# First adaLN part and first four projection units in quarters of the features, with fillers and the filter's transform at other places

## The chip, the cores and the metric

The kernel runs on one core of one Trainium2 chip. The metric is the device time of one execution in microseconds (us); lower is better. Everything is in float32 apart from a few small bf16 masks, and nearly all of the time goes to products on TensorE (PE in the rows). The other engines are VectorE (DVE), ScalarE (ACT), GpSimd (POOL) and SyncE (SP). SP issues the loads of the weights on one DMA queue, GpSimd those of constants, parameters and caches on another.

## The reference, cut to what matters

Two groups of 128 tokens (context and latent) pass through two layers with the same structure:

```python
mod = silu(cond) @ w_ada + b_ada                 # six parts of 1024: shift, scale, gate, twice
h = rms_norm(x, norm1) * (1 + sc1) + sh1         # 1024 features
parts = h @ w_in                                 # projection; its first columns are the Hyena branch
uc = short_conv(parts_hy, conv_w)                # x0, x1, v
filt = hyena_filter(...)                         # sin(z @ f_w1), sin(.. @ f_w2), @ f_w3, * decay, / sum(abs)
yb = x0 * irfft(rfft(v * x1) * rfft(filt))       # long convolution
...                                              # differential attention, retention, gates
x = x + g1 * (merged @ w_out)
x = x + g2 * moe(rms_norm(x, norm2) * (1 + sc2) + sh2)   # 16 experts, all weights are loaded
```

## The kernel before

All engines run programs written out by hand, each in order, tied by semaphores. Features lie on the 128 partitions (8 tiles of features, `KT = 8`), the 256 tokens on the free axis. A projection unit `u` is one weight piece of 1024 KB (1024 features by 256 columns): 16 products of 256 columns, two for each tile of features, into PSUM bank `u % 4`. ScalarE and VectorE empty that bank before unit `u + 4` may take it.

The opening of layer 0 differs from the rest. There is no earlier work to hide the norm and the modulation behind, so the program interleaves them:

- `norm_sum(0)` (L931) sums the squares that ScalarE made of x (`squares`), VectorE and ScalarE make the inverse root (`norm_mean`, `norm_root`, `norm_inverse`), and `norm_scale` multiplies the 8 tiles.
- `ada(0, 0, ..)` and `ada(0, 1, ..)` (L871) make shift and scale for features 0 to 511 and 512 to 1023. A half is 4 weight pieces; the conditioning vector is the stationary operand (32 columns wide), and four column groups of PE work side by side. `mod_rows` copies the sums out on ScalarE, `ada_turn` (L883) transposes them, `mod_add` adds the bias on VectorE, `norm_shift` applies them on ScalarE (context) and VectorE (latent).
- `first_units_of_first` (L958, in `proj_part`) runs units 0 to 3 with the first half of the features, then with the second. Their weights come in two transfers of 512 KB each.
- `spin(6, 16)` (L859) is filler: 16 products of ones that nobody reads.
- `filter_step(0, 0..4)` makes the Hyena filter: steps 0 and 1 the small hidden layers (L895, L900), step 2 the taps (L909), step 3 the sum of their absolute values (L915), step 4 the transform of the filter, 6 products of 512 columns (L922, L923). Step 2 waits for constants and parameters that GpSimd loads with `pool.dma_start(par..)` (L786) and `pool.dma_start(cst..)` (L788). GpSimd issues these two only once the last pieces of the opening's adaLN weights have landed (the wait at L779).

VectorE's program behind the opening is one sequence: `taps_decay` (needs step 2 and the constants), the short convolution of unit 0, that of unit 1, `taps_scale` (needs step 3; step 4 waits for it), the conditioning row `cond_wide`, the convolutions of units 2 and 3, `decay_tables` (for the retention), then `make_parts` chunks, which make the remaining adaLN parts (L1903, two operations of 1024 columns a chunk), between the convolutions of units 4 and 5, and last z = v * x1. PE's `z_transpose(layer, 0)` (L1009) stands behind unit 7 in PE's program and waits for z. ScalarE's sequence there is: first step of the convolution of unit 0 (`conv_mid`, L1579), `taps_abs` (L1497), the tanh for `cond_wide` (L1585), then `conv_mid` of unit 1 and so on; the three copies of the transformed filter (L1590) and its part of `decay_tables` stand behind unit 3.

Each SP transfer waits, in order, for its ring slot, and the chunks of `mod_weights` stand between the weight pieces in SP's queue; the first of them waits for `cond_wide`.

## Time and profile before

| | |
|---|---|
| median of 3 runs | 1124.31 us (1124.25 to 1126.82) |
| the profiled execution's own time | 1125.91 us |
| its span in the trace | 1124.1 us |
| busy in the span: PE / weight load / DVE / ACT / POOL | 96% / 68% / 48% / 19% / 4% |
| first matmul of the opening's norm | 6.94 us |
| first product of unit 0 | 23.58 us |
| unit 4 begins (behind the filter's transform) | 68.5 us |
| z_transpose(0, 0) | 96.12 us |

The span is 1.8 us shorter than the execution's own time. Times in the rows count from the span's start. A PE product in float32 is two MATMUL instructions in the trace, so a unit of 16 products is x32 there. The granted clock of PE (PEclk) is given in tenths or hundredths of full speed, 1.00 for 2.4 GHz and 0.50 for 1.2 GHz.

### The profile page before, as it was taken

How to read it: one execution, taken by the hardware profiler on the slowest of the kernel's cores; microseconds unless marked ns; L12 is line 12 of the kernel's file. 1: busy time of each engine (PE TensorE's matmuls, PEld its weight loads, DVE VectorE, ACT ScalarE, POOL GpSimd, SP SyncE). 2: the span in 40 equal slices, each digit the busy share in tenths (PEclk: the TensorE clock that was granted, in tenths of full speed). 3: DMA queues.
4: the chain of work that ended last, by engine and by line, in shares of the span. 5: the costliest groups of instructions: out<-in, count | busy, mean ns of one | idle time of the engine just before them, and what ended most of it. 6: DMA issues, size and time to landing. Idle time of an engine off the chain costs nothing.

```text
span 1124.1 us, 15636 instructions
## 1 busy us (share of the span) xinstructions
PE 1084.1 (96%) x6000; PEld 766.9 (68%) x6000; DVE 537.3 (48%) x1175; ACT 210.3 (19%) x446; POOL 41.4 (4%) x84
## 2 busy tenths in 40 slices
PE   6999999999999999999899999999999999999995
PEld 5778888888887445454358888888888854454433
DVE  2378887677855411121063887656643461111103
ACT  3341012232012100111033311132310310000001
POOL 0001110000000000000000112000000000000000
PEclk9999999999999999999999999999999999999999
DMA  9757865675598899999985397466457889999993
GB/s 379 306 208 278 310 252 211 257 300 201 204 415 341 341 422 421 421 420 420 419 341 206 134 345 270 164 267 262 173 220 257 327 355 405 421 421 421 419 421 147
DMA packets 58383, 351.38 MB, mean 313 GB/s; under 512 B 7248, under 2 KB 7424, under 8 KB 23232
## 3 DMA queue, kind: packets, MB, share of 16 engines
q1 hardware_dynamic: 54144, 337.75, 75.5%
q0 software_dynamic: 4160, 12.58, 3.0%
q8 instruction: 50, 0.82, 0.3%
q14 instruction: 29, 0.24, 0.1%
HBM read 346.08 MB, written 2.65 MB: 310 GB/s over the span
## 4 chain that ended last, share of the span: by engine, by line
PE 87%; DMA 6%; DVE 3%; ACT 2%; issue 1%; SPq 0%; DVEq 0%; ACTq 0%
PE bank L947 27%; PE bank L1263 16%; PE bank L1133 7%; PE bank L1290 7%; PE bank L942 5%; PE bank L1154 5%; PE bank L1246 4%; DMA lent<-in_experts 4%; PE bank L1311 3%; PE bank L958 3%; DMA ring<-in_experts 2%; PE bank L931 1%; PE bank L871 1%; PE bank L1078 1%; PE bank L1016 1%
## 5 line engine op out<-in xcount | busy, mean ns | idle before, releaser
L947 PE MATMUL bank<-h,ring 128*128 128x256 f32 x1472 | 324.8, 380 | 0.0
L947 PEld LDWEIGHTS bank<-h,ring 128*128 128x128 f32 x1472 | 277.4, 190 | 40.5 <-issue 3.7
L1903 DVE SCALAR_TENSOR_TENSOR ring<-ring 128x1024 f32<-128x1024 f32 x160 | 189.6, 1223 | 16.8 <-DMA ring<-in_mod_weights 7.3
L1263 PE MATMUL bank<-ring,gates 128*32 128x512 f32 (+2 forms) x560 | 119.7, 593 | 2.4 <-ACTq L1767 2.0
L1263 PE MATMUL bank<-lent,gates 128*32 128x512 f32 (+2 forms) x456 | 115.7, 610 | 4.5 <-DMA lent<-in_experts 3.8
L1263 PEld LDWEIGHTS bank<-ring,gates 128*32 128x32 f32 (+2 forms) x560 | 35.4, 120 | 57.0 <-issue 54.5
L1263 PEld LDWEIGHTS bank<-lent,gates 128*32 128x32 f32 (+2 forms) x456 | 34.9, 127 | 54.6 <-issue 53.5
L2417 DVE COPY uc_zt_dsum<-bank 128x512 f32<-128x512 f32 x14 | 9.7, 692 | 107.4 <-PE bank L1290 107.4
L1133 PE MATMUL bank<-lent,ring 128*128 128x256 f32 x256 | 56.4, 380 | 0.0
L942 PE MATMUL bank<-ring,h 128*128 128x256 f32 x256 | 56.2, 379 | 0.0
L1311 PEld LDWEIGHTS bank<-gates,uc_zt_dsum 128*128 128x128 f32 x224 | 41.4, 190 | 21.1 <-issue 16.1
L1311 PE MATMUL bank<-gates,uc_zt_dsum 128*128 128x256 f32 x224 | 52.3, 385 | 3.4 <-DVE uc_zt_dsum L2417 1.8
L1154 PE MATMUL bank<-uc_zt_dsum,ring 128*128 128x256 f32 x256 | 55.6, 379 | 0.0
L1290 PE MATMUL bank<-ring,gates 128*32 128x512 f32 (+2 forms) x272 | 53.7, 594 | 1.5 <-issue 1.2
L1246 PE MATMUL bank<-uc_zt_dsum,gates 128*128 128x128 f32 x448 | 54.7, 281 | 0.4 <-DVE uc_zt_dsum L1811 0.4
L1246 PEld LDWEIGHTS bank<-uc_zt_dsum,gates 128*128 128x128 f32 x448 | 52.9, 197 | 2.4 <-issue 1.6
L1819 DVE SCALAR_TENSOR_TENSOR gates<-gates,bank 128x512 f32<-128x512 f32 x14 | 9.6, 687 | 92.9 <-issue 75.4
L1154 PEld LDWEIGHTS bank<-uc_zt_dsum,ring 128*128 128x128 f32 x256 | 48.6, 190 | 6.6
L1133 PEld LDWEIGHTS bank<-lent,ring 128*128 128x128 f32 x256 | 48.5, 190 | 6.5
L942 PEld LDWEIGHTS bank<-ring,h 128*128 128x128 f32 x256 | 48.2, 190 | 6.3
L1290 PE MATMUL bank<-lent,gates 128*32 128x512 f32 (+2 forms) x184 | 47.2, 594 | 0.0
L1811 DVE TENSOR_TENSOR gates<-gates,bank 128x512 f32<-128x512 f32 x14 | 9.6, 688 | 78.1 <-PE bank L1263 78.1
(287 smaller groups left out, 1207.0 us busy)
## 6 DMA issues: line engine op xcount, KB each, us to landing
ring<-in_weights SPq DMA_DIRECT2D x84, 1024.0 KB, 7.8
ring<-in_experts SPq DMA_DIRECT2D x84, 1024.0 KB, 15.4
lent<-in_experts SPq DMA_DIRECT2D x66, 1024.0 KB, 15.4
ring<-in_mod_weights SPq DMA_DIRECT2D x80, 512.0 KB, 4.8
h<-in_experts SPq DMA_DIRECT2D x10, 1024.0 KB, 18.7
uc_zt_dsum<-in_experts SPq DMA_DIRECT2D x9, 1024.0 KB, 18.4
par_rinv_condT<-in_experts SPq DMA_DIRECT2D x6, 1024.0 KB, 13.7
va_vr<-in_experts SPq DMA_DIRECT2D x6, 1024.0 KB, 10.6
```

The costliest lines, as they stand in the source:

```text
L871: last = pe.matmul(bank[b][32 * j:32 * j + 32, 0:256], condT[:, k, :], w[:, 4 * (k % 2) + j, :], start=(k == 0), stop=(k == KT - 1), skip_ ...
L931: last = pe.matmul(bank[4][:, 0:TOK], ones[:, :], h[:, k, :], start=(k == 0), stop=(k == KT - 1))
L942: last = pe.matmul(bank[b][:, g * 256:(g + 1) * 256], h[:, k, g_cols(g)], w[:, k, :], start=(k == 0), stop=(k == KT - 1))
L947: last = pe.matmul(bank[b][:, c * TOK:(c + 1) * TOK], w[:, k, c * P:(c + 1) * P], h[:, k, :], start=(k == 0), stop=(k == KT - 1))
L958: last = pe.matmul(bank[u][:, c * TOK:(c + 1) * TOK], w[:, k, c * P:(c + 1) * P], h[:, k, :], start=(k == 0 and c == 0), stop=(k == KT - 1 ...
L1133: last = pe.matmul(bank[b][:, c * TOK:(c + 1) * TOK], w[:, k, d * P:(d + 1) * P], src[:, k, :], start=(k == 0), stop=(k == 3))
L1154: last = pe.matmul(out[c], w[:, k, c * P:(c + 1) * P], merged[:, k, :], start=(k == 0), stop=(k == KT - 1))
L1246: last = pe.matmul(bank[4 + half][:, c * P:(c + 1) * P], htok[:, g, k * P:(k + 1) * P], pick[p % 2][:, g, :], start=(g == 0), stop=(g == 1))
L1263: last = pe.matmul(bank[b][rows, :], hgat[:, 4 * half + f, rows], w[j][:, f, :], start=(half == 1 and f == 0), stop=(half == 0 and f == 3) ...
L1290: last = pe.matmul(bank[5 - half][rows, :], actT[p % 2][:, f, rows], w[j][:, f, :], start=(f == 0), stop=(f == 3), skip_group_check=True)
L1311: last = pe.matmul(bank[dt // 2][:, (dt % 2) * TOK:(dt % 2 + 1) * TOK], ysb[:, dt * P:(dt + 1) * P], matrix, start=(fresh and dt % 2 == 0) ...
L1903: last = dve.scalar_tensor_tensor(out, w, 0.5, cond_wide[:, c, :], ALU.mult, ALU.mult, accum_out=mod_all[:, of, row, c:c + 1])
```

## The change

The adaLN part of the opening is cut into four quarters of the features instead of two halves: a quarter is 2 weight pieces, its products have 128 moving columns instead of 256, there is one transpose, and VectorE adds the bias with one operation in place of four. Units 0 to 3 run over two tiles of features at a time in four rounds, and their weights come in four transfers of 256 KB each. A round holds: unit 0, unit 1, the next adaLN quarter, unit 2, its transpose, unit 3; filter steps 0 and 1 follow unit 0 in the second and third round, step 2 follows unit 0 in the last, step 3 comes behind it. VectorE scales two tiles before the first quarter and six behind it. The filler (14 products) stands ahead of the norm's sums instead of 16 behind them. Filter step 4 of layer 0 stands behind unit 4 instead of ahead of it; the copies of the transformed filter on ScalarE and `decay_tables` on ScalarE and VectorE stand behind unit 4 instead of unit 3, in both layers. GpSimd's wait is for the last quarter's pieces.

```diff
-ADA_PIECES = 4
+ADA_PIECES = 2
+ADA_QUARTERS = 4
...
-OPENING = [("ada", 0, 0)] + [("proj", 0, u) for u in range(FIRST_UNITS)] + [("ada", 0, 1)]
-OPENING_DONE = [("ada", 0, 0), ("ada", 0, 1)] + [("proj", 0, u) for u in range(FIRST_UNITS)]
+OPENING = ([("ada", 0, 0)] + [("proj", 0, u) for u in range(FIRST_UNITS)] +
+           [("ada", 0, q) for q in range(1, ADA_QUARTERS)])
+OPENING_DONE = [("ada", 0, q) for q in range(ADA_QUARTERS)] + [("proj", 0, u) for u in range(FIRST_UNITS)]
 def transfers(item):
-    return 2 if item in OPENING and item[0] == "proj" else 1
+    return ADA_QUARTERS if item in OPENING and item[0] == "proj" else 1
...
-                        if transfers((kind, layer, number)) == 2:
+                        if transfers((kind, layer, number)) > 1:
                             begun.append((n, weights[dense, :, :]))
-                            fetch(weights[dense, :, :], slice(0, PIECE // 2))
+                            fetch(weights[dense, :, :], slice(0, PIECE // ADA_QUARTERS))
                         else:
                             fetch(weights[dense, :, :])
                         dense += 1
-                    if (kind, layer, number) == OPENING[-1]:
+                    if kind == "ada" and number:
+                        cols = slice(PIECE // ADA_QUARTERS * number, PIECE // ADA_QUARTERS * (number + 1))
                         for at, source in begun:
-                            sp.wait_ge(s_weights_in[SLOT[at]], 16 * (FILL[at] - 1))
-                            sp.dma_start(slot_of(at)[:, PIECE // 2:], source[:, PIECE // 2:]).then_inc(
+                            sp.wait_ge(s_weights_in[SLOT[at]], 16 * (FILL[at] - ADA_QUARTERS + number))
+                            sp.dma_start(slot_of(at)[:, cols], source[:, cols]).then_inc(
                                 s_weights_in[SLOT[at]], 16)
...
-            last = [item for item in PLAN if item in OPENING].index(("ada", 0, 1))
-            first = sum(PLAN_PIECES[kind] for kind, _, _ in PLAN[:last])
+            first = sum(PLAN_PIECES[kind] for kind, _, _ in OPENING[:-1])
             for at in range(first, first + ADA_PIECES):
                 pool.wait_ge(s_weights_in[SLOT[at]], 16 * FILL[at])
...
-                    pool.wait_ge(s_weights_used, END["ada", 0, 1])
+                    pool.wait_ge(s_weights_used, END["ada", 0, ADA_QUARTERS - 1])
...
                 for i in range(ADA_PIECES):
-                    w = piece(256)
-                    for k in (2 * i, 2 * i + 1):
+                    w = piece(P)
+                    for k in range(4 * i, 4 * i + 4):
                         for j in range(4):
-                            last = pe.matmul(bank[b][32 * j:32 * j + 32, 0:256], condT[:, k, :],
-                                             w[:, 4 * (k % 2) + j, :], start=(k == 0), stop=(k == KT - 1),
+                            last = pe.matmul(bank[b][32 * j:32 * j + 32, 0:P], condT[:, k, :],
+                                             w[:, 4 * (k % 4) + j, :], start=(k == 0), stop=(k == KT - 1),
                                              skip_group_check=True)
...
-                for t in range(2):
-                    last = pe.transpose(bank[b][:, t * P:(t + 1) * P],
-                                        mod_row[:, n % 2, t * P:(t + 1) * P], ident)
-                last.then_inc(s_mod_sum, 1)
+                pe.transpose(bank[b][:, 0:P], mod_row[:, n % 2, 0:P], ident).then_inc(s_mod_sum, 1)
...
-                w, at = [], []
-                def begin(u):
-                    at.append(FETCH_OF[USE_ORDER[pieces[0]]])
-                    w.append(piece(256, 1))
+                at = [FETCH_OF[USE_ORDER[pieces[0] + u]] for u in range(FIRST_UNITS)]
+                w = [piece(256, whole=False) for u in range(FIRST_UNITS)]
+                for u in range(FIRST_UNITS):
                     take(u)
-                for u in range(3):
-                    begin(u)
-                    for k in range(4):
-                        proj_part(0, u, w[u], k)
-                    if u < 2:
-                        filter_step(0, u)
-                begin(3)
-                ada(0, 1, 6)
-                for k in range(2):
-                    proj_part(0, 3, w[3], k)
-                ada_turn(0, 1, 7)
-                for k in range(2, 4):
-                    proj_part(0, 3, w[3], k)
-                for u in range(FIRST_UNITS):
-                    landed(at[u])
-                    for k in range(4, KT):
-                        last = proj_part(0, u, w[u], k)
-                    last.then_inc(s_weights_used, 1)
-                    if u != 2:
-                        filter_step(0, 2 + (u + 1) // 2)
+                for q in range(ADA_QUARTERS):
+                    for u in range(FIRST_UNITS):
+                        landed(at[u], ADA_QUARTERS - 1 - q)
+                        for k in (2 * q, 2 * q + 1):
+                            last = proj_part(0, u, w[u], k)
+                        if q == ADA_QUARTERS - 1:
+                            last.then_inc(s_weights_used, 1)
+                            if u == 0:
+                                filter_step(0, 2)
+                            continue
+                        if u == 0 and q:
+                            filter_step(0, q - 1)
+                        if u == 1:
+                            ada(0, q + 1, 6)
+                        if u == 2:
+                            ada_turn(0, q + 1, 7)
+                filter_step(0, 3)
...
+            spin(5, 14)
             norm_sum(0)
             for layer in range(DEPTH):
                 if layer == 0:
                     pe.wait_ge(s_cond_ready, 1)
-                    spin(6, 16)
-                    ada(0, 0, 4)
-                    ada_turn(0, 0, 5)
+                    ada(0, 0, 6)
+                    ada_turn(0, 0, 7)
                     first_units_of_first()
                 else:
                     first_units(layer)
                 for u in range(U_MERGE):
                     if u >= (2 if layer else 4):
                         proj(layer, u)
+                    if u == 4 and layer == 0:
+                        filter_step(0, 4)
...
-                    mod_rows(0, 0, 4)
-                    norm_shift(0, range(4))
-                    hid_sine(0, 0)
-                    hid_sine(0, 1)
-                    mod_rows(0, 1, 6)
-                    norm_shift(0, range(4, KT))
+                    for q in range(ADA_QUARTERS):
+                        mod_rows(0, q, 6)
+                        norm_shift(0, (2 * q, 2 * q + 1))
+                        if 0 < q < 3:
+                            hid_sine(0, q - 1)
...
-                    if u == 3:
+                    if u == 4:
...
+            def mod_add(q, b):
+                at = slice(2 * q, 2 * q + 2)
...
-                    norm_scale(0)
-                    mod_add(0, 0, 5)
-                    norm_shift(0, range(4))
-                    sine_arg(0, 0)
-                    sine_arg(0, 1)
-                    mod_add(0, 1, 7)
-                    norm_shift(0, range(4, KT))
+                    norm_scale(0, (0, 1))
+                    for q in range(ADA_QUARTERS):
+                        mod_add(q, 7)
+                        norm_shift(0, (2 * q, 2 * q + 1))
+                        if q == 0:
+                            norm_scale(0, range(2, KT))
+                        elif q < 3:
+                            sine_arg(0, q - 1)
...
                         taps_scale(0)
-                    if u == 3:
+                    if u == 4:
                         decay_tables()
```

PE, the opening (bank is PSUM, h the normalized features, ring and lent weight slots, par_rinv_condT the conditioning vector, its row, or parameters; va_vr and sm the filter's taps and hidden layer). Before:

```order
L931 MATMUL bank<-h,ones 128x256 x8
L859 MATMUL bank<-ones 128x128 x16
L871 MATMUL bank<-ring,par_rinv_condT 32x256 x32
L883 MATMUL bank<-cst,par_rinv_condT 128x128 x2
L958 MATMUL bank<-h,ring 128x256 x8
L895 MATMUL bank<-cst,par_rinv_condT 64x128
L958 MATMUL bank<-h,lent 128x256 x8
```

And now, the same stretch to the end of the first round:

```order
L854 MATMUL bank<-ones 128x128 x14
L923 MATMUL bank<-h,ones 128x256 x8
L866 MATMUL bank<-ring,par_rinv_condT 32x128 x32
L877 MATMUL bank<-cst,par_rinv_condT 128x128
L950 MATMUL bank<-h,ring 128x256 x8
L866 MATMUL bank<-lent,par_rinv_condT 32x128 x32
L950 MATMUL bank<-h,ring 128x256 x4
L877 MATMUL bank<-cst,par_rinv_condT 128x128
L950 MATMUL bank<-h,lent 128x256 x4
```

The filler moved ahead of the norm's sums, and the first adaLN products feed the first unit after 32 products of half the width.

PE, from the last round to z_transpose. Before:

```order
L909 MATMUL bank<-par_rinv_condT,sm 128x512 x2
L958 MATMUL bank<-h,lent 128x256 x8
L915 MATMUL bank<-va_vr,ones 128x512 x2
L958 MATMUL bank<-h,lent 128x256 x16
L922 MATMUL bank<-va_vr,cst 128x512
...
L947 MATMUL bank<-h,ring 128x256 x64
L1009 MATMUL bank<-cst,uc_zt_dsum 128x128 x4
```

And now:

```order
L901 MATMUL bank<-par_rinv_condT,sm 128x512 x2
L950 MATMUL bank<-h,ring 128x256 x8
L950 MATMUL bank<-h,lent 128x256 x4
L907 MATMUL bank<-va_vr,ones 128x512 x2
L939 MATMUL bank<-h,ring 128x256 x16
L914 MATMUL bank<-va_vr,cst 128x512
...
L939 MATMUL bank<-h,ring 128x256 x48
L994 MATMUL bank<-cst,uc_zt_dsum 128x128 x4
```

Between step 2 (L909, now L901) and z_transpose (L1009, now L994) PE has 24 products of the first units before and 12 now; the other 12 moved ahead of step 2.

VectorE, from the convolution of units 2 and 3 to z (uc_zt_dsum<-bank is a convolution, the sm rows and their neighbours are `decay_tables`, ring,modT<-ring a chunk). Before:

```order
L1819 SCALAR_TENSOR_TENSOR uc_zt_dsum<-bank,par_rinv_condT,uc_zt_dsum 128x2x127 x8
L1811 TENSOR_TENSOR lent<-par_rinv_condT 128x2x64
L1972 TENSOR_REDUCE sm<-lent 128x2
...
L1811 TENSOR_TENSOR uc_zt_dsum<-uc_zt_dsum,lent 128x512
L1903 SCALAR_TENSOR_TENSOR ring,modT<-ring 128x1024 x2
L1819 SCALAR_TENSOR_TENSOR uc_zt_dsum<-bank,par_rinv_condT,uc_zt_dsum 128x2x127 x4
L1903 SCALAR_TENSOR_TENSOR ring,modT<-ring 128x1024 x2
```

And now:

```order
L1805 SCALAR_TENSOR_TENSOR uc_zt_dsum<-bank,par_rinv_condT,uc_zt_dsum 128x2x127 x8
L1876 SCALAR_TENSOR_TENSOR ring,modT<-ring 128x1024 x2
L1805 SCALAR_TENSOR_TENSOR uc_zt_dsum<-bank,par_rinv_condT,uc_zt_dsum 128x2x127 x4
L1797 TENSOR_TENSOR lent<-par_rinv_condT 128x2x64
L1946 TENSOR_REDUCE sm<-lent 128x2
...
L1797 TENSOR_TENSOR uc_zt_dsum<-uc_zt_dsum,lent 128x512
L1876 SCALAR_TENSOR_TENSOR ring,modT<-ring 128x1024 x2
```

One chunk and the convolution of unit 4 moved ahead of the decay tables; nothing was added to the sequence or taken from it.

## Rows read from the trace of the kernel before

**Rows 1.** Timeline of PE: start, duration, line, shape, xcount [idle before <-releaser].

```profile
6.94 6.56 PE L931 MATMUL bank<-h,ones 128*128 128x256 f32 x16 [6.94 <-ACT h L1461]
13.34 3.73 PE L859 MATMUL bank<-ones 128*128 128x128 f32 x32
17.00 3.66 PE L871 MATMUL bank<-ring,par_rinv_condT 128*32 128x256 f32 x64
...
23.58 5.09 PE L958 MATMUL bank<-h,ring 128*128 128x256 f32 x16 [1.91 <-ACT h L1475]
...
47.95 1.99 PE L909 MATMUL bank<-par_rinv_condT,sm 64*128 64x512 f32 x4
...
55.14 7.07 PE L958 MATMUL bank<-h,lent 128*128 128x256 f32 x32
63.24 1.12 PE L922 MATMUL bank<-va_vr,cst 128*128 128x512 f32 x2 [1.03 <-DVEq L1924]
...
68.50 27.79 PE L947 MATMUL bank<-h,ring 128*128 128x256 f32 x128
96.12 0.60 PE L1009 MATMUL bank<-cst,uc_zt_dsum 128*128 128x128 f32 x4
```

**Rows 2.** The same view of VectorE, 12 to 24 us.

```profile
14.60 1.75 DVE L1830 RECIPROCAL rmsi<-tmp 128x256 f32<-128x256 f32 x1 [0.64 <-ACT tmp L1466]
16.39 2.77 DVE L1811 TENSOR_TENSOR h<-x,rmsi 128x256 f32<-128x256 f32 x8
21.79 0.75 DVE L1811 TENSOR_TENSOR modT<-bank,modp 128x4 f32<-128x4 f32 x4 [2.62 <-PE bank L883]
```

**Rows 3.** The same view of PE at layer 1's norm.

```profile
576.00 3.62 PE L931 MATMUL bank<-h,ones 128*128 128x256 f32 x16
```

**Rows 4.** Windows: stretch, its length, busy us (xcount) of PE, PEld, PEclk, DMA share, GB/s.

```profile
347.50:348.60 1.10, 1.06 (x28) 0.80 (x28) 1.00 1.05 439
```

**Rows 5.** Windows, all engines: PE, PEld, DVE, ACT, POOL, then PEclk, DMA share, GB/s.

```profile
9.00:33.30 24.30, 21.80 (x148) 16.79 (x148) 8.68 (x26) 4.70 (x9) 0.00 (x0) 0.93 1.01 415
23.00:26.40 3.40, 2.82 (x7) 2.31 (x8) 1.12 (x4) 2.87 (x5) 0.00 (x0) 0.50 1.02 429
545.20:548.60 3.40, 3.40 (x24) 1.09 (x18) 0.00 (x0) 0.00 (x0) 0.00 (x0) 0.51 1.01 422
```

**Rows 6.** Timeline of GpSimd, its issues behind the opening's weights.

```profile
33.88 0.54 POOL L786 DMA_DIRECT2D par_rinv_condT<-in_params  x1 [30.80 <-DMA ring<-in_weights]
34.41 0.54 POOL L788 DMA_DIRECT2D cst<-in_consts  x1
```

**Rows 7.** DMA issues, 0 to 75 us: xcount, KB each, us to landing.

```profile
cst<-in_consts POOLq DMA_DIRECT2D x1, 1345.0 KB, 10.5
```

**Rows 8.** DMA queues, 44 to 48 us: packets, MB, share of 16 engines.

```profile
q1 hardware_dynamic: 115, 0.84, 50.6%
q0 software_dynamic: 105, 0.85, 51.1%
```

**Rows 9.** Timeline of VectorE, 45 to 94 us.

```profile
56.22 2.03 DVE L1819 SCALAR_TENSOR_TENSOR uc_zt_dsum<-bank,par_rinv_condT,uc_zt_dsum 128x254 f32<-128x254 f32 x4 [3.11 <-ACT uc_zt_dsum L1579]
...
80.51 1.22 DVE L1903 SCALAR_TENSOR_TENSOR ring<-ring 128x1024 f32<-128x1024 f32 x1
...
82.81 2.02 DVE L1819 SCALAR_TENSOR_TENSOR uc_zt_dsum<-bank,par_rinv_condT,uc_zt_dsum 128x254 f32<-128x254 f32 x4
...
91.90 1.22 DVE L1811 TENSOR_TENSOR uc_zt_dsum<-uc_zt_dsum 128x1024 f32<-128x1024 f32 x1
```

**Rows 10.** Timeline of PE in layer 1 and behind the experts of layer 0.

```profile
544.19 5.34 PE L1263 MATMUL bank<-lent,gates 128*32 128x512 f32 x32 [3.81 <-DMA lent<-in_experts]
...
598.41 41.60 PE L947 MATMUL bank<-h,ring 128*128 128x256 f32 x192
639.85 0.60 PE L1009 MATMUL bank<-cst,uc_zt_dsum 128*128 128x128 f32 x4
```

**Rows 11.** Timeline of VectorE in layer 1.

```profile
637.33 1.22 DVE L1811 TENSOR_TENSOR uc_zt_dsum<-uc_zt_dsum 128x1024 f32<-128x1024 f32 x1
```

More of the change, by code:

```diff
@@ L118 @@
 FIRST_UNITS = 4
-OPENING = [("ada", 0, 0)] + [("proj", 0, u) for u in range(FIRST_UNITS)] + [("ada", 0, 1)]
-OPENING_DONE = [("ada", 0, 0), ("ada", 0, 1)] + [("proj", 0, u) for u in range(FIRST_UNITS)]
+OPENING = ([("ada", 0, 0)] + [("proj", 0, u) for u in range(FIRST_UNITS)] +
+           [("ada", 0, q) for q in range(1, ADA_QUARTERS)])
+OPENING_DONE = [("ada", 0, q) for q in range(ADA_QUARTERS)] + [("proj", 0, u) for u in range(FIRST_UNITS)]
 def transfers(item):
-    return 2 if item in OPENING and item[0] == "proj" else 1
-def ada_parts(layer, q):
-    if (layer, q) in ((0, 0), (0, 1)):
-        return [(part, 2 * q + c) for part in range(2) for c in range(2)]
-    return [(q, c) for c in range(4)]
+    return ADA_QUARTERS if item in OPENING and item[0] == "proj" else 1
 def weight_plan():
@@ L1469, in norm_shift @@
                 if layer == 0:
-                    sc_e.wait_ge(s_mod_ready, 1 + ada_at(0, tiles_[0] // 4))
+                    sc_e.wait_ge(s_mod_ready, 1 + ada_at(0, tiles_[0] // 2))
                 else:
@@ L1485, in mod_rows @@
                     sc_e.wait_ge(s_mod_sum, n - 1)
-                sc_e.activation(mod_row[:, n % 2, :], bank[b][:, 0:256], ACT.Copy).then_inc(
+                sc_e.activation(mod_row[:, n % 2, 0:P], bank[b][:, 0:P], ACT.Copy).then_inc(
                     s_mod_rows_copied, 1)
@@ L2607, in lay_out @@
         if kind == "ada":
-            columns_ = [blocks(a["w_ada"][l], D * part + 256 * c, 256).reshape(P, KT, 256) for part, c in ada_parts(l, n)]
-            pieces += [np.stack([w[:, k] for k in (2 * i, 2 * i + 1) for w in columns_], 1).reshape(P, PIECE)
+            columns_ = [blocks(a["w_ada"][l], D * part + P * t, P).reshape(P, KT, P)
+                        for part in range(2) for t in (2 * n, 2 * n + 1)]
+            pieces += [np.stack([w[:, k] for k in range(4 * i, 4 * i + 4) for w in columns_], 1).reshape(P, PIECE)
                        for i in range(ADA_PIECES)]
```

29 lines of the change are left out of this document (7 added, 22 removed).

## The prediction, as put on record before the changed kernel ran

> **What bounds the kernel now.** I read the timeline of PE first. It is busy for 96% of the span, so a microsecond counts only where PE waits or runs slowly, and the opening has such places. The norm's 16 instructions take 6.56 us from 6.94 on; the same 16 take 3.62 in layer 1 [rows 1, 3], so PE is at the lower of its two levels there. Then come 3.73 us of filler, 3.66 of adaLN products, and 1.91 of waiting before unit 0 starts at 23.58 [rows 1]. Behind that wait the granted clock is 0.50 from 23.0 to 26.4 [rows 5]. The next wait is 1.03 us at 63.24, ahead of the filter's transform. From 68.50 to z_transpose at 96.12 PE runs without a gap [rows 1].
>
> I read the timeline of VectorE second, because z_transpose waits for it. From unit 1's convolution at 56.22 to the end of z at 91.90 + 1.22 = 93.12 it works through one fixed sequence [rows 9], and the only thing that sets its start is filter step 2 at 47.95 [rows 1]: taps, their absolute values, the tanh row and only then unit 1 follow it on ScalarE and VectorE, and the convolution of unit 1 waited 3.11 us for ScalarE. So z is ready 93.12 - 47.95 = 45.2 us behind step 2, and PE came only 3.0 us later. This slack decides the change.
>
> I read GpSimd's transfers third: step 2 needs the constants. They are issued at 34.41, behind a wait for the opening's weights [rows 6], and land 10.5 us later [rows 7], at 44.9, 3 us before PE came to step 2.
>
> **The start.** The filler ahead of the sums waits for memsets alone. Its 28 instructions take 3.3 us at the rate of [rows 1], twice that at the lower level, so it ends at 5 to 8 us. The sums then take 3.6 if PE is at the higher level: end at 10.9, against 13.5 (earliest 6.94 + 3.62 = 10.6; at the lower level 7.9 + 6.6 = 14.5). Behind the sums come mean, root and reciprocal, whose end lay 2.85 us behind the sums' end; two scaled tiles at 0.35; one bias operation at 0.19 (a quarter of 0.75); and the 1.04 us from the bias' end at 22.54 to unit 0 at 23.58 [rows 1, 2]. That is 4.8, so unit 0 starts at 15.7 (15.4 to 19.3), about 8 us earlier. The first quarter's products lie beside that chain.
>
> **PE up to step 2.** A unit costs 27.79 / 4 = 6.95 us [rows 1], a quarter of one 1.74. Ahead of step 2 stand 13 such quarters, 22.6 us. An adaLN quarter has as many instructions as a half had (64), each half as long. Lower bound 1.83, half of 3.66; upper bound 2.4, by the router's products with the same shape, 28 instructions in 1.06 us [rows 4], tail included. I take 1.9, since starts count and not tails: three quarters 5.7. Three turns and two filter steps are single products, 1.5 together. Sum 29.8: PE reaches step 2 at 45.5. A spell at half clock behind the wait ahead of unit 0 would make it 47.2. The weights' quarters come at 3 MB for some 9 us of products, 7.6 us of transfer at 415 GB/s [rows 5], so they keep pace.
>
> **The constants.** GpSimd's wait now ends behind three quarters of the first units' weights and all adaLN pieces, 1 MB more than before (two halves): 2.5 us at 415 GB/s. Issue at 36.9, landing 10.5 later, 47.4. Lower bound: they land before PE comes, 45.1 to 45.5. Upper bound: units 4 and 5 (2.1 MB, 5.0 us) are now in SP's queue before the constants are issued, and the two queues halve the engines between them (50.6% and 51.1% in [rows 8]), which can add 2.5 us: 50. I take 47.4, since before, too, those two units shared the engines with the constants. Step 2 then begins at 47.5, 0.45 us earlier than before. PE has waited some 2 us for it; here the early start stops being worth anything.
>
> The Trainium skill, "DMA: Bandwidth & Descriptors", section "Queues, rings and completion order", says that each engine goes round robin between the queues that have work. By that rule alone, with all of both units still ahead, the landing would be the upper bound of 50, and the time the one of the third rival; the trace agrees with the sharing itself, but how much of the two units is left by then only the changed run can show.
>
> **From step 2 to z_transpose.** VectorE's sequence keeps its operations; a chunk and a convolution change places with the decay tables. z is ready 45.2 behind step 2, at 92.7. PE has less left: step 2 1.99, 12 products 5.2, step 3 about 1.9, the transform 5.3 (63.24 to 68.50), four units 27.8 = 42.1, so it is there at 89.6 and waits 3.1 us. The transform's own 1.03 wait goes (unit 4 covers taps_scale). z_transpose at 92.8 is 3.3 earlier than 96.12. The wait replaces the lost gain: what queues behind z_transpose is unit 8 and all that follows.
>
> **What the wait costs beside itself.** Behind idle spells of 1.91 and 3.81 us the clock was 0.50 to 0.51 over 3.4 us [rows 1, 5, 10]. Half of 3.4 is 1.7 at most, 0 at least; I take 1.4, since the idle end falls partly into the spell.
>
> **Layer 1.** There z ends at 637.33 + 1.22 = 638.55 and PE comes at 639.85 [rows 10, 11], a slack of 1.3. The decay tables now wait for unit 4 instead of unit 3, one unit later (41.60 / 6 = 6.9), while a chunk (80.51 to 82.81, 2.3) and a convolution (2.02 and 0.2 of gap, [rows 9]) leave their tail: z comes 2.4 us later, at 640.95. PE waits 1.1 there (0 if the tables' waits shrink, 2.8 if the clock falls too).
>
> **The sum.** 3.3 - 1.4 - 1.1 = 0.8 us saved. Later stages follow PE and move with it. On the profiled execution's span of 1124.1 (own time 1125.91, inside the runs' spread) that is 1123.3; on the median of 1124.31 it is 1123.5. About 0.3%, 3.4 us, is what a measurement can tell from no change.
>
> **The rivals.**
>
> *Constants early.* They land before PE, step 2 starts at 45.5, z_transpose at 90.8, 5.3 earlier; less 2.5 is 2.8: 1121.5, and 1119.7 at the earliest start without a clock spell at z_transpose. For it: alone the transfer would need half of the 10.5. Against: SP's queue is fuller now.
>
> *VectorE does not hold z.* If its sequence shrinks (its waits for ScalarE in the decay tables), PE goes through at 89.6, 6.5 earlier, less 1.1: 1118.9. Against: VectorE's operations alone fill most of those 45 us.
>
> *Constants late.* Step 2 at 50, z_transpose at 95.3, 0.8 earlier; less 2.5: 1126.0. It is a loss from step 2 at 48.3 on, and 0.3% slower from 51.7 on. For it: fair sharing with a full queue.
>
> *Narrow products are paid by the piece.* If an instruction of 128 columns costs what one of 256 did (3.66 / 64 = 57 ns), a quarter is 3.66, step 2 comes 5.3 later than PE's 45.5 to 47.2, at about 51.6, and the time is 1127.6. Against: [rows 4], 38 ns with the tail.
>
> The Trainium skill, "TensorE: Matmul & The Clock Gate", section "Back-to-back issue gap", gives about 81 ns for each matmul in a stream with 128 columns. By that a quarter is 5.2 us and the time near 1132; [rows 4] stand against it, since four column groups run side by side there.
>
> *The filler does not lift the clock.* Unit 0 at 19.3, step 2 at 49.1: z_transpose at 94.4, 1125.1.
>
> **The numbers.** Chances: my forecast 0.50 (its own range 1121 to 1126: step 2 at 46.5 to 48.5, each half-clock price 0 to 1.7), constants early 0.20, VectorE not holding 0.09, constants late 0.12, narrow products 0.04, no lift 0.05. Faster by over 0.3% (below 1120.9): the second, half of the first and a tail of the forecast, 0.27. Slower (above 1127.7): half of the two late ones and a small tail, 0.12. The rest is 0.61. The range from 1118.7 to 1127.2 holds all but the tails of the rivals.
>
> **What the new profile would show.** Right: unit 0 near 15.7; step 2 waiting for a DMA near 47; z_transpose waiting 2 to 4 us for VectorE near 93, then PEclk 0.5; layer 1's z_transpose waiting about 1 us. Wrong: step 2 without a wait, an adaLN quarter over 2.5 us, or no wait at z_transpose.

## The result, and the profile after

The changed kernel takes 1127.48 us in the median (20 executions, 1125.43 to 1131.1), the kernel before 1123.13 us beside it (20 executions, 1121.43 to 1126.82). The ratio is 1.0038 with a 95% interval of 1.0029 to 1.0046: some 4 us slower, above the forecast of 1123.5 and just outside the range. The profiled execution of the changed kernel took 1127.76 us, its span is 1126.0.

Timeline of PE in the changed kernel (start, duration, line, shape, count, idle time before and what ended it); it answers to [rows 1, 3, 10]:

```profile
7.31 3.62 PE L923 MATMUL bank<-h,ones 128*128 128x256 f32 x16
...
15.69 3.69 PE L950 MATMUL bank<-h,ring 128*128 128x256 f32 x16 [1.72 <-ACT h L1462]
...
29.18 1.95 PE L866 MATMUL bank<-ring,par_rinv_condT 128*32 128x128 f32 x64
...
44.39 1.89 PE L950 MATMUL bank<-h,ring 128*128 128x256 f32 x8
49.82 2.23 PE L901 MATMUL bank<-par_rinv_condT,sm 64*128 64x512 f32 x4 [3.54 <-DMA cst<-in_consts]
...
95.35 0.74 PE L994 MATMUL bank<-cst,uc_zt_dsum 128*128 128x128 f32 x4 [2.04 <-DVEq L2006]
95.88 15.63 PE L934 MATMUL bank<-ring,h 128*128 128x256 f32 x64
...
639.90 0.66 PE L994 MATMUL bank<-cst,uc_zt_dsum 128*128 128x128 f32 x4 [1.01 <-DVEq L2006]
```

Read down the idle times. The sums run at the upper level, unit 0 begins 8 us earlier, and PE is through with everything ahead of filter step 2 at 44.39 + 1.89 = 46.28. Then it waits 3.54 us for the constants, 2.04 us at z_transpose, and 1.01 us at z_transpose of layer 1. Of 8 us gained at the start 0.77 are left at z_transpose (96.12 before), and the two units behind it take 15.63 us where the same 64 instructions took 13.98 before:

```profile
96.56 13.98 PE L942 MATMUL bank<-ring,h 128*128 128x256 f32 x64
```

The windows of the changed kernel at those places (last columns PEclk, DMA share, GB/s) say why; they answer to [rows 5]:

```profile
51.40:54.80 3.40, 3.40 (x8) 2.28 (x8) 2.64 (x6) 1.81 (x2) 0.00 (x0) 0.50 0.02 5
95.80:99.20 3.40, 3.40 (x10) 2.74 (x9) 3.29 (x7) 0.60 (x1) 2.89 (x6) 0.50 0.98 378
```

Half clock (PEclk 0.50) stands behind both waits. The one behind step 2 cost z some 0.2 us (step 2 took 2.23 us, 1.99 before) and PE nothing more, since z sets the next wait; the one behind z_transpose cost 15.63 - 13.98 = 1.65 us.

GpSimd's issues in the changed kernel, which answer to [rows 6], then the DMA issues (us to landing) of that stretch, which answer to [rows 7]:

```profile
37.76 0.54 POOL L781 DMA_DIRECT2D par_rinv_condT<-in_params  x1 [34.67 <-DMA lent<-in_weights]
38.28 0.53 POOL L783 DMA_DIRECT2D cst<-in_consts  x1
```

```profile
ring<-in_weights SPq DMA_DIRECT2D x2, 1024.0 KB, 11.5
cst<-in_consts POOLq DMA_DIRECT2D x1, 1345.0 KB, 11.5
```

The first of the two groups is units 4 and 5, which SP issued at 33.0, five us ahead of the constants. The constants land at 38.28 + 11.5 = 49.8, the moment step 2 begins. What the two DMA queues moved (q1 is SP's, q0 GpSimd's; packets, MB, share of 16 engines), which answers to [rows 8], in the changed kernel from 38 to 41, 41 to 43.5 and 43.5 to 49.5 us:

```profile
q1 hardware_dynamic: 199, 1.30, 105.0%
...
q1 hardware_dynamic: 78, 0.58, 55.9%
q0 software_dynamic: 70, 0.38, 38.0%
...
q0 software_dynamic: 313, 2.47, 98.3%
q1 hardware_dynamic: 24, 0.11, 4.3%
```

And in the kernel before, from 36 to 40 us:

```profile
q0 software_dynamic: 231, 1.64, 98.0%
q1 hardware_dynamic: 44, 0.11, 7.2%
```

So the queues did not simply halve the engines. In the changed kernel GpSimd's queue, whose first transfer (the parameters) is issued at 37.76, moves nothing until 41 while SP's has all engines, then less than half, and from 43.5 on has them almost to itself. In the kernel before, with the first issue at 33.88, it had them almost to itself from 36 to 40, ahead of units 4 and 5. The shares of [rows 8], 44 to 48 us, are of a time when the constants were landing (44.9).

VectorE in the changed kernel, for [rows 9, 11]: the end of z in layer 0, and in layer 1:

```profile
94.02 1.22 DVE L1797 TENSOR_TENSOR uc_zt_dsum<-uc_zt_dsum 128x1024 f32<-128x1024 f32 x1
...
638.57 1.22 DVE L1797 TENSOR_TENSOR uc_zt_dsum<-uc_zt_dsum 128x1024 f32<-128x1024 f32 x1
```

z is ready at 95.24, 45.4 us behind step 2. In layer 1 it is ready at 639.79, and PE starts at 639.90.

So by the two profiles the change costs -0.77 + 1.65 + 1.01 = 1.9 us. That this is also the difference of the spans (1126.0 - 1124.1) is luck: each profile has one more stretch at half clock, among the experts, where the other has none. First the kernel before, then the changed kernel:

```profile
357.50:360.90 3.40, 3.40 (x18) 3.40 (x18) 1.25 (x4) 0.00 (x0) 0.00 (x0) 0.50 0.85 313
...
901.30:904.70 3.40, 3.40 (x18) 3.40 (x18) 1.25 (x4) 0.00 (x0) 0.00 (x0) 0.51 0.83 287
```

The first costs the kernel before about what the changed one has lost, so at z_transpose of layer 1 the two are nearly level (639.85 and 639.90); the second brings the difference back. The wait of PE just ahead of them, 1.28 and 1.29 us, is in both layers of both profiles. Behind 100 us the changed kernel has no wait of PE of 0.9 us or more that the kernel before lacks, but for the 1.01.

The medians differ by 4.35 us. The other 2.4 us were open when the experiments began.

### The profile page after: what moved, and what is told of

Its sections match the earlier page's. It is cut to its first block, busy times and chain, and to the rows that moved or that the text cites. A ratio compares the mean times of both kernels' runs of the same rounds, so it can differ in the third digit from the quotient of the medians.

```text
span 1126.0 us, 15905 instructions
## 1 busy us (share of the span) xinstructions
PE 1086.4 (96%) x6124; PEld 770.4 (68%) x6124; DVE 536.9 (48%) x1173; ACT 210.6 (19%) x448; POOL 41.2 (4%) x84
## 4 chain that ended last, share of the span: by engine, by line
PE 80%; DMA 10%; DVE 6%; ACT 3%; issue 1%; SPq 1%; DVEq 0%; POOL 0%; ACTq 0%; POOLq 0%
PE bank L939 23%; PE bank L1248 16%; PE bank L1118 7%; PE bank L1275 7%; PE bank L934 5%; PE bank L1139 5%; PE bank L1231 4%; DMA lent<-in_experts 4%; PE bank L1296 3%; DMA lent<-in_weights 3%; DMA ring<-in_experts 2%; PE bank L950 2%; DMA cst<-in_consts 1%; DVE uc_zt_dsum L1805 1%; DVE ring L1876 1%
## 5 line engine op out<-in xcount | busy, mean ns | idle before, releaser
L1296 PEld LDWEIGHTS bank<-gates,uc_zt_dsum 128*128 128x128 f32 x224 | 41.4, 190 | 21.1 <-issue 16.1
L1275 PE MATMUL bank<-lent,gates 128*32 128x512 f32 (+2 forms) x184 | 47.2, 594 | 0.0
## 6 DMA issues: line engine op xcount, KB each, us to landing
par_rinv_condT<-in_experts SPq DMA_DIRECT2D x6, 1024.0 KB, 13.7
```

The source lines that it names most:

```text
L1275: last = pe.matmul(bank[5 - half][rows, :], actT[p % 2][:, f, rows], w[j][:, f, :], start=(f == 0), stop=(f == 3), skip_group_check=True)
L1296: last = pe.matmul(bank[dt // 2][:, (dt % 2) * TOK:(dt % 2 + 1) * TOK], ysb[:, dt * P:(dt + 1) * P], matrix, start=(fresh and dt % 2 == 0) ...
```

## The experiments

All of them were timed beside the kernel before, and a ratio is always to that. The theory behind the first four (A): the constants, which share the DMA engines with other transfers, set step 2, step 2 sets z, z makes PE wait, half clock follows the wait, and layer 1 adds 1 us of its own.

**The kernel before, again.** No edit.

> The kernel before, measured against itself, for the size of the noise and for a second profile of it. Theory A (the half-clock stretch at 357.5 us in the profiled execution of before, 1.7 us, is a matter of the single execution, and most executions of before lack it): ratio 1.000 within 0.1%, and the new profile has no half-clock stretch at 357.5 or has one at another place behind 350. Theory B (the profiled execution of before was a typical one, so the changed kernel loses 2.4 us in places that its profile did not show): the same stretches at 23, 357.5 and 545 again, and a span near 1124.1.

Measured: 1.0003 (0.9985 to 1.0020), 1123.6 us in the median, single executions from 1121.07 to 1128.78. Its profile, PE's timeline:

```profile
6.90 5.09 PE L931 MATMUL bank<-h,ones 128*128 128x256 f32 x16 [6.90 <-ACT h L1461]
...
94.90 0.60 PE L1009 MATMUL bank<-cst,uc_zt_dsum 128*128 128x128 f32 x4
```

The same kernel reaches z_transpose at 94.90 here and at 96.12 in [rows 1], because the sums were at the lower level for a shorter time (5.09 against 6.56 us), and the granted clock from 357.5 to 360.9 is 1.00. So the profile that the prediction worked from was later at the start than this one, by 1.2 us, and it had a half-clock stretch (357.5) that is not there in every execution. Its execution, 1125.91 us, was 2.8 us above the median of 20 (1123.13); the two items together, 1.2 + 1.65, are about as much. Theory A holds.

**The changed kernel, again.** No edit.

> The changed kernel itself, beside the same runs of before, for a second profile of it. Theory A (step 2 at the constants' landing, z 45.4 behind it, wait at z_transpose, 1.0 us in layer 1; the rest is in which executions have half clock where): step 2 at 49.5 to 50.2, z_transpose at 95.0 to 96.8, wait of 1.0 in layer 1, ratio 1.0025 to 1.0045. Theory B (something in the changed kernel that the first profile did not show takes 2 us more): a wait of PE behind 100 us that is not in the first profile.

Measured: 1.0028 (1.0015 to 1.0040). Its profile, PE's timeline, then the windows:

```profile
49.81 3.59 PE L901 MATMUL bank<-par_rinv_condT,sm 64*128 64x512 f32 x4 [2.04 <-DMA cst<-in_consts]
...
97.06 0.66 PE L994 MATMUL bank<-cst,uc_zt_dsum 128*128 128x128 f32 x4 [2.05 <-DVEq L2006]
```

```profile
50.00:56.80 6.80, 6.80 (x12) 3.63 (x12) 3.31 (x6) 2.44 (x3) 0.00 (x0) 0.50 0.05 19
97.80:101.20 3.40, 3.40 (x10) 2.69 (x9) 3.29 (x7) 0.55 (x1) 2.58 (x6) 0.50 1.02 394
```

Step 2 begins at the same moment as in the first profile, but the half clock that follows the wait now covers step 2 itself: 3.59 us instead of 2.23. VectorE's sequence hangs on its end, so z comes 47.1 us behind its start, and z_transpose at 97.06. This is a price that the prediction left out: a wait at step 2 delays the very instructions that VectorE waits for. There is no wait of PE of 0.9 us or more behind 100 us that the first profile lacks, so theory B falls. The half clock at 901.3 is not in this profile either.

**Constants issued earlier.** GpSimd waits for one piece of the last adaLN quarter only:

```diff
-            for at in range(first, first + ADA_PIECES):
-                pool.wait_ge(s_weights_in[SLOT[at]], 16 * FILL[at])
+            pool.wait_ge(s_weights_in[SLOT[first]], 16 * FILL[first])
```

> The changed kernel, with GpSimd's wait ahead of parameters and constants ending at the first piece of the last adaLN quarter (landed 34.70) instead of its last (37.20). Theory A (the constants, sharing the engines with SP's queue, set step 2 and with it z): issue at 35, landing at 44.7 to 47, step 2 at 46.3 to 47, z_transpose at 91.8 to 92.5 instead of 95.35, 2.8 to 3.5 us less than the changed kernel, ratio to before 1.0007 to 1.0014. Rival C (what the constants gain the weights lose: the last adaLN piece lands at 40 or later and PE waits there): 0 to 1.5 us less, ratio 1.0025 to 1.0038. Rival D (z does not hang on step 2): no difference, 1.0038.

Measured: 1.0025 (1.0009 to 1.0040). GpSimd's issue, the landing time and step 2:

```profile
35.85 0.53 POOL L782 DMA_DIRECT2D cst<-in_consts  x1
```

```profile
cst<-in_consts POOLq DMA_DIRECT2D x1, 1345.0 KB, 13.7
```

```profile
49.59 3.78 PE L900 MATMUL bank<-par_rinv_condT,sm 64*128 64x512 f32 x4 [2.15 <-DMA cst<-in_consts]
```

A miss: issued 2.4 us earlier, the constants land 0.2 us earlier. The interval of the ratio holds the 1.0014 of theory A as well as the 1.0038 of rival D, so the profile has to decide. It does not show rival C's mechanism, since PE waits for no adaLN piece in the last quarter. An earlier issue did not bring the constants in. What else the engines carried was left as the cause: units 4 and 5, which are issued ahead of them here too. That named the next experiment.

**Units 4 and 5 behind the constants.** SP issues them only when the constants are there:

```diff
+                if (kind, layer, number) == ("proj", 0, FIRST_UNITS):
+                    sp.wait_ge(s_consts_in, 16)
```

> The changed kernel, with SP's queue holding the weights of unit 4 (and what follows) back until the constants have landed. Theory A (units 4 and 5, issued at 33 ahead of the constants, take half of the engines or more from them; this is why step 2 came at 49.8 in the changed kernel and at 49.6 even with GpSimd's issue 2.4 us earlier): constants land at 44 to 45.5, step 2 at 46.3 to 47.8 without a long wait, z_transpose at 91.7 to 93.2, 2.2 to 3.6 us less than the changed kernel, 1.0006 to 1.0018. Rival I (the transfers hold step 2 by GpSimd's issues, not by the neighbour): step 2 at 48.5 or later, 1.0027 or more. Rival J (units 4 or 5 are then late): PE waits for a weight between 60 and 80.

Measured: 1.0005 (0.9992 to 1.0018). The constants' landing time; the queues from 40 to 46 us; PE's timeline:

```profile
cst<-in_consts POOLq DMA_DIRECT2D x1, 1345.0 KB, 8.1
```

```profile
q0 software_dynamic: 320, 2.43, 101.3%
```

```profile
47.88 1.99 PE L903 MATMUL bank<-par_rinv_condT,sm 64*128 64x512 f32 x4
...
93.09 0.66 PE L996 MATMUL bank<-cst,uc_zt_dsum 128*128 128x128 f32 x4 [3.36 <-DVEq L2008]
```

GpSimd's queue has the engines to itself. The constants, issued at 38.46, land at 38.46 + 8.1 = 46.6 instead of 49.8, and PE comes to step 2 without waiting for them (at 47.88, since half clock from 16.1 to 19.5 had cost it 1.7). z_transpose comes 2.3 us earlier than in the changed kernel, and no unit is late. So units 4 and 5 ahead of the constants cost these 3.2 us in the changed kernel; this cause of the late step 2 is shown. The wait at z_transpose is now longer, 3.36 us, as it must be when VectorE's sequence is what holds it. No half clock followed it in this profile (granted clock 1.00 from 93.1 to 96.5).

**Filler in the wait at z_transpose.** Eight products that nobody reads, ahead of it:

```diff
                     if u == 7:
+                        if layer == 0:
+                            spin(5, 8)
                         z_transpose(layer, 0)
```

> The changed kernel, with 8 filler products (1.9 us at full clock) ahead of z_transpose of layer 0, so that PE is busy in most of the wait for z. Theory A (the idle wait brings the half-clock stretch at 95): z_transpose at 95.2 to 95.6, no half-clock stretch within 5 us behind it, 1.7 us less than the changed kernel or a little more, ratio to before 1.0015 to 1.0023. Rival K (the stretch follows from what PE did over a longer time, not from this wait): stretch still there, no difference, 1.0038 or slightly above.

Measured: 1.0015 (1.0003 to 1.0026), as theory A had it: z_transpose at 95.15 and a granted clock of 1.00 behind it.

```profile
95.20:98.60 3.40, 3.40 (x18) 3.06 (x19) 3.24 (x5) 0.60 (x1) 1.95 (x4) 1.00 0.94 319
```

But the run before shows a wait of 3.36 us, without filler, that half clock did not follow either. So the ratio fits the filler, but that the filler did it is not shown.

**One chunk of VectorE's work later.** `AT_HOOK` counts the chunks at each place of VectorE's program; the first 1 of each layer becomes 0 and a later place gets it:

```diff
-AT_HOOK = [[1, 1, 1, 6, 2, 3, 5, 2, 2, 2, 1, 1, 1, 1,
+AT_HOOK = [[0, 1, 1, 6, 2, 3, 5, 2, 2, 2, 1, 2, 1, 1,
...
-           [1, 1, 1, 5, 1, 3, 4, 1, 1, 2, 0, 1,
+           [0, 1, 1, 5, 1, 3, 4, 1, 1, 2, 1, 1,
```

> The changed kernel, with one chunk of VectorE's (two operations of 1.22 us) in each layer moved from behind the convolution of unit 3 to a hook far behind z (in the softmax). Theory A (VectorE's sequence behind step 2 sets z): z 2.3 us earlier in both layers, wait at z_transpose of layer 0 about 0 instead of 2.04, no half clock behind it, no wait of 1.01 in layer 1: 4.0 to 4.8 us less than the changed kernel, ratio to before 0.9995 to 1.0003. Rival L (something else releases z_transpose: unit 5's convolution or ScalarE): 1 us or less gained. Rival M (the chunk is missed later): a new wait for VectorE behind 170 us, 1.002 or more.

Measured: 1.0006 (0.9992 to 1.0021). PE's timeline, then VectorE's in layer 1:

```profile
93.56 0.66 PE L994 MATMUL bank<-cst,uc_zt_dsum 128*128 128x128 f32 x4
...
639.42 0.66 PE L994 MATMUL bank<-cst,uc_zt_dsum 128*128 128x128 f32 x4 [1.01 <-DVEq L2006]
```

```profile
618.85 2.04 DVE L1805 SCALAR_TENSOR_TENSOR uc_zt_dsum<-bank,par_rinv_condT,uc_zt_dsum 128x254 f32<-128x254 f32 x4 [4.87 <-ACT uc_zt_dsum L1565]
```

In layer 0 the wait is gone, with step 2 as late as in the changed kernel (50.10): VectorE's sequence did hold z_transpose. In layer 1 nothing changed, which I had wrong: there VectorE now idles 4.87 us ahead of unit 4's convolution (2.26 in the changed kernel), so the chunk had lain in idle time, and only the decay tables behind that convolution set z.

**Decay tables of layer 1 back behind unit 3.**

```diff
-                    if u == 4:
+                    if u == (3 if layer else 4):
                         decay_tables()
```

(and the same for the copies of the filter on ScalarE)

> The changed kernel, with the copies of the transformed filter and the decay tables behind unit 3 again in layer 1 alone. Theory A: z of layer 1 is ready 2.4 us earlier, z_transpose there waits no more (1.01 us before), 1.0 us less than the changed kernel, ratio to before 1.0029. Rival E (in most executions that wait also brings 1.7 us of half clock, which the profiled one did not show): 2.7 us less, 1.0014. Rival F (a later wait takes the place): no difference, 1.0038.

Measured: 1.0025 (1.0009 to 1.0040). z_transpose of layer 1 follows PE's work without a wait:

```profile
640.60 0.60 PE L994 MATMUL bank<-cst,uc_zt_dsum 128*128 128x128 f32 x4
```

The mechanism is shown. The size is not: the interval holds theory A's 1.0029, rival E's 1.0014 and no difference from the changed kernel. In this profile half clock stood from 94.4 to 101.2, twice as long as in the first.

**The filler alone, in the kernel before.**

```diff
+            spin(6, 16)
             norm_sum(0)
...
-                    spin(6, 16)
                     ada(0, 0, 4)
```

> The kernel before, with one part of the change alone: the 16 filler products stand ahead of the norm's sums instead of behind them. Theory A (the start was held by the sums at the lower clock and by the filler; the constants land at 44.9 as before): sums in 3.6 us, unit 0 at 20 to 21, step 2 at 45.0, z at 90.2, PE at z_transpose about 93.1 without a wait: 2.8 to 3.0 us less than before, ratio 0.9973 to 0.9975. Rival G (the halves' weights hold PE, the quarters are needed): PE waits for a transfer ahead of step 2, less than 1.5 us gained, 0.9987 or above. Rival H (the wait at step 2 brings half clock behind z_transpose as in the changed kernel): 0.9988 to 1.000.

Measured: 0.9992 (0.9979 to 1.0006). PE's timeline:

```profile
14.40 1.07 PE L871 MATMUL bank<-ring,par_rinv_condT 128*32 128x256 f32 x16 [1.24 <-DMA ring<-in_weights]
16.89 1.07 PE L871 MATMUL bank<-ring,par_rinv_condT 128*32 128x256 f32 x16 [1.42 <-DMA ring<-in_weights]
...
47.22 1.99 PE L909 MATMUL bank<-par_rinv_condT,sm 64*128 64x512 f32 x4 [0.97 <-DMA cst<-in_consts]
49.13 5.41 PE L958 MATMUL bank<-h,lent 128*128 128x256 f32 x16
```

A miss. With halves PE waits for the third and fourth adaLN piece, as rival G has it, and unit 0 comes at 21.13. But step 2 also waits 0.97 us for the constants, and half clock behind it makes the next 16 instructions take 5.41 us instead of 3.72, which is near rival H; the ratio lies in the range of both. z_transpose comes at 95.78, between the two profiles of the kernel before, and the ratio's 0.9 us are not clear of noise. So the filler's place alone did not bring the 3 us that were expected.

**Both mends in the changed kernel.** Units 4 and 5 behind the constants; two chunks of layer 0 (its table begins with 0, 0, 1, and two places in the softmax take one more each) and one of layer 1 moved as above.

> The changed kernel, with unit 4's weights behind the constants as in the run that does this alone, two chunks of layer 0 and one of layer 1 moved behind z. Theory A: step 2 at 46.3 to 47.5, z ready at 87.2 to 88.4, PE at z_transpose at 88.1 to 89.2, no wait, no half clock there, none in layer 1: 8 to 10 us less than the changed kernel, ratio to before 0.9950 to 0.9967. Rival M (VectorE or the weights are late further on): new waits of PE between 90 and 200, ratio 0.9975 or more.

Measured: 0.9961 (0.9947 to 0.9975), 1118.88 us. PE's timeline:

```profile
46.56 1.99 PE L903 MATMUL bank<-par_rinv_condT,sm 64*128 64x512 f32 x4
...
88.26 0.60 PE L996 MATMUL bank<-cst,uc_zt_dsum 128*128 128x128 f32 x4
...
632.87 0.66 PE L996 MATMUL bank<-cst,uc_zt_dsum 128*128 128x128 f32 x4 [1.36 <-DVEq L2008]
```

Neither place of layer 0 waits, PE waits nowhere between 88 and 200 us (rival M), z_transpose comes 7.1 us earlier than in the changed kernel and 7.9 earlier than in [rows 1]. Layer 1 still waits.

**The same, with layer 1 mended by the tables instead of the chunk.**

> As the run with both mends, but in layer 1 the chunk stays where the changed kernel has it and the decay tables and filter copies go back behind unit 3. Theory A (in layer 1 the moved chunk lay in VectorE's idle time ahead of unit 4, so only the place of the decay tables sets z there): step 2 at 46.5, z_transpose at 88.3 in layer 0 without a wait; no wait in layer 1 instead of 1.36: ratio to before 0.994 to 0.996. Rival F (a later wait takes its place): the same as that run, 0.9961 or more.

Measured: 0.9943 (0.9930 to 0.9956), 1116.78 us in the median of 5 executions: 6.4 us faster than the kernel before by the ratio. PE's timeline:

```profile
21.97 1.08 PE L868 MATMUL bank<-lent,par_rinv_condT 128*32 128x128 f32 x32 [1.33 <-DMA lent<-in_weights]
...
89.47 0.60 PE L996 MATMUL bank<-cst,uc_zt_dsum 128*128 128x128 f32 x4
...
631.96 0.60 PE L996 MATMUL bank<-cst,uc_zt_dsum 128*128 128x128 f32 x4
```

No wait at either z_transpose. What PE now waits for in the opening is the second piece of the second adaLN quarter, 1.33 us. z_transpose came 1.2 us later than expected for that reason. The interval overlaps that of the run before, so what layer 1 gained shows in the profile (no wait instead of 1.36 us) and not in the ratio.

**All mends without the quarters**, in the kernel before (with the filler ahead of the sums).

> The kernel before (halves), with the filler ahead of the sums, unit 4's weights behind the constants and two chunks of layer 0 moved behind z: all the mends, without the quarters. Theory A (the quarters put 13 of 16 parts of the first units ahead of step 2 instead of 10 and start unit 0 earlier, which is worth something once neither transfers nor VectorE wait): step 2 at 46.3, z_transpose at 93 to 94.5, ratio to before 0.997 to 0.999, some 5 us slower than the mended quarters. Rival N (the mends alone do it, the quarters nothing): within 1.5 us of the mended quarters, 0.9965 or less.

Measured: 0.9993 (0.9981 to 1.0004), 1122.99 us, 6.2 us behind the mended quarters. z_transpose comes at 95.64. Half clock lay over a long stretch of its opening, and unit 0 took 6.63 us in place of 3.69:

```profile
17.30:27.50 10.20, 7.72 (x28) 5.32 (x21) 1.93 (x9) 3.31 (x6) 0.00 (x0) 0.50 1.02 421
```

Rival N falls: even the fastest of the 11 executions, 1121.93, is 5 us behind the median of the mended quarters. The mends alone are worth almost nothing to the halves; the gain needs the change as well. Which part of it was not taken apart: beside the quarters, this run lacks step 4 and layer 0's decay tables at their later places.

**The mended quarters with the filler behind the sums.**

```diff
-            spin(5, 14)
             norm_sum(0)
...
+                    spin(5, 14)
                     ada(0, 0, 6)
```

> As the mended quarters with the decay tables of layer 1 back, but the 14 filler products stand behind the norm's sums again. Theory A (the filler's place is worth the lower clock of the sums, 1.5 to 3 us, and its own 3.3 us): sums from 6.9 to 12 or 13.5, unit 0 at 21 to 23, step 2 at 51.5 to 53.5 without a wait for constants, z_transpose at 93.5 to 95.5, 5 to 7 us slower than without this edit, ratio to before 0.9995 to 1.002. Rival O (the early start is mostly given back at the constants): 2 us slower or less, 0.997.

Measured: 0.9979 (0.9963 to 0.9994), 1121.19 us: 4.4 us slower than without this edit, between the two theories. PE's timeline:

```profile
6.99 5.11 PE L925 MATMUL bank<-h,ones 128*128 128x256 f32 x16 [6.99 <-ACT h L1450]
...
19.22 5.38 PE L952 MATMUL bank<-h,ring 128*128 128x256 f32 x16 [1.32 <-ACT h L1464]
...
92.91 0.60 PE L996 MATMUL bank<-cst,uc_zt_dsum 128*128 128x128 f32 x4
```

Unit 0 is 3.8 us later (19.22 against 15.44), not 6 to 8. The sums took 5.1 us, not 6.6, and end 1.4 us later than without the edit. The other 2.4 us go with the filler, less than its 3.29: part of it lies beside VectorE's chain of mean, root and reciprocal, which unit 0 waits for anyway.

## Why the prediction was wrong

Point by point, with the first and the second profile of the changed kernel:

| step of the prediction | forecast | measured |
|---|---|---|
| unit 0 | 15.7 | 15.69, 15.31 |
| an adaLN quarter's products | 1.9 | 1.95, 1.95 |
| PE ready for step 2 | 45.5 (47.2 after half clock) | 46.28, 47.77 |
| constants issued | 36.9 | 38.28, 38.29 |
| step 2 begins, when they land | 47.5 | 49.82, 49.81 |
| z ready behind step 2 | 45.2 | 45.4, 47.1 |
| wait at z_transpose | 3.1 | 2.04, 2.05 |
| z_transpose | 92.8 | 95.35, 97.06 |
| half clock behind it | 1.4 | 1.65, about 1.7 |
| wait in layer 1 | 1.1 | 1.01, 1.02 |

**The step that failed is the constants' landing.** The prediction took 47.4, and it was 49.8. Its reason for leaving out the units was that they had shared the engines with the constants before, too. The traces show otherwise: before, the constants were issued (34.41) ahead of units 4 and 5 (37.75 and 38.61), and their queue had 98% of the engines from 36 to 40, so that only the tail of their transfer, to 44.9, lay beside the units; now the units are issued 5 us ahead, and GpSimd's queue moves nothing until 41. The run with units 4 and 5 held back shows what this costs in the changed kernel: 8.1 us to landing in place of 11.5.

Against the sum, 1.4 us of the miss are in the issue and 1.0 in the transfer. The issue came 3.9 us later than before, not the 2.5 that were priced by 1 MB. Most of the 1.4 can be seen at 11 to 13 us, when the first 256 KB transfers are under way (first before, then the changed kernel; last column GB/s):

```profile
11.00:13.00 2.00, 2.00 (x7) 1.61 (x6) 0.00 (x0) 0.00 (x0) 0.00 (x0) 1.00 1.01 422
...
11.00:13.00 2.00, 1.84 (x64) 1.48 (x58) 1.36 (x2) 0.42 (x1) 0.00 (x0) 1.00 0.85 200
```

There 0.44 MB fewer were moved, by an estimate some 1 us at 422 GB/s; why is open. The transfer took 11.5 us, not 10.5; in the second profile of the kernel before it took 11.1, so this part may be smaller.

The rival *constants late* had this place and this moment. That its 50 was met is in part luck: it added 2.5 us to the transfer for two queues that halve the engines, and the transfer was 1.0 longer and the issue 1.4 later.

The Trainium skill, "DMA: Bandwidth & Descriptors", section "Queues, rings and completion order", has each engine go round robin between the queues that have work. The trace agrees from 41 to 43.5 us at most (55.9% and 38.0%). From 38 to 41 the other queue moved alone, though the parameters had been issued at 37.76; whether GpSimd's queue had anything ready by then no run shows. With units 4 and 5 held back its first data moved behind 39 us, 1.1 us after the issue at 37.94; in the changed kernel behind 41, 3.2 us after it.

**A price was missing.** Step 2 itself runs behind its wait, at half clock in the second profile, so that z comes up to 1.7 us later still. The rival *constants late* has no such term: it is 1.7 us slower than its base (1126.0 against 1124.31), and the two measurements are 3.1 and 4.3 us slower than theirs.

**The base was a late execution.** The forecast's 96.12 for z_transpose of the kernel before is 94.90 in the other profile, so a gain counted from 96.12 is 1.2 us too large against that one. With the means of two profiles each: z_transpose 95.51 before and 96.21 after, +0.7; half clock behind it 1.7; layer 1 1.0; together 3.4 us. The ratios of the two measurements, 1.0028 and 1.0038, are 3.1 and 4.3 us, so no large part is left over. Of the 5.1 us between the forecast (0.8 faster) and the medians (4.35 slower), the late landing is 2.3 (step 2 at 49.8, not 47.5), the later z behind step 2 0.2 in the one profile and 1.9 in the other, and the base 1.2: together 3.7 and 5.4. It is an account from two profiles each, and how often half clock falls where in the executions without a profile is not known.

**What was right:** the start, the quarters' products, that VectorE's sequence and not PE sets z_transpose, that the early start is given back there, and layer 1 with its cause.

## What to carry to other kernels

An early start is worth what the latest of the next inputs lets through. Work out for each of them when it lands, and what was issued ahead of it on the other queue: here issuing it 2.4 us earlier gained 0.2 us, and holding back what was not needed yet gained 3.2. When a transfer of the kernel before is taken as the price, look at who had the engines while it was under way, in stretches of a microsecond or two: the prediction took shares from a stretch in which the constants had nearly landed. And take at least two profiles of the kernel before as the base: where half clock falls differs between executions (here by 1.2 us at the start and 1.65 at 357.5), and two differences that cancel can make a wrong account close.

## What the runs showed of the hardware

Half clock is less regular than the prediction took it. It followed the wait at z_transpose for 3.4 us after 2.04 and 2.05 us of idling, stood for 6.8 us from the end of a wait of 3.38 in the run with layer 1's tables back, and did not come at all after 3.36 us in the run with units 4 and 5 held back. Among the experts a wait of 1.28 or 1.29 us stands in each layer of the first profiles of both kernels; half clock followed it at 357.5 in the one and at 901.3 in the other, and not in the other two places. The Trainium skill, "TensorE: Matmul & The Clock Gate", section "What's actually happening", says that the monitor's window is free-running and does not start with the kernel, so that the moment of a change varies between executions. The two profiles of the changed kernel agree with that: step 2 began at 49.82 and 49.81, and half clock at 51.4 and 50.0.

Two queues need not share the 16 engines evenly: in the changed kernel the one whose transfers were issued later moved nothing for 3.2 us, had 38% for 2.5 us, and 98% behind that. The 1345 KB of constants took 8.1 us to landing with the other queue held back, 11.5 with 2 MB issued ahead of them there, and 13.7 when issued 2.4 us earlier, behind the same 2 MB.
